# A two-layer decoder trunk on one core: rotary products read straight from PSUM, and weight halves of the sparse-attention stage in a new order

**Profiler page.** The page is one execution under the profiler, slowest core; times in us unless marked ns, Lnnn a source line. Parts: engine busy times, 40 slices in busy tenths (PEclk is TensorE's granted clock), DMA queues, the critical chain, the costliest instruction groups (busy, mean ns, idle before and its releaser), DMA issues.

```text
span 2352.1 us, 30551 instructions
## 1 busy us (share of the span) xinstructions
PE 2324.5 (99%) x11559; PEld 1961.3 (83%) x11559; DVE 1575.2 (67%) x2075; ACT 1132.9 (48%) x1560; POOL 34.4 (1%) x79
## 2 busy tenths in 40 slices
PE   9999999999999999999999999999999999999998
PEld 8899988888888888888888887788888888888886
DVE  6767785676666666755588758867766666666556
ACT  5446655554434444444465446566444444444443
POOL 1000000100000000000000000000000000000001
PEclk9999999999999999999999999999999999999999
DMA  7555442845555565655547653254655555565553
GB/s 271 193 183 197 162 144 90 316 133 197 193 187 193 195 196 195 226 189 193 196 162 239 213 178 105 93 197 163 206 189 194 196 196 182 196 229 197 196 192 111
DMA packets 180486, 440.03 MB, mean 187 GB/s; under 512 B 7352, under 2 KB 19776, under 8 KB 166064
## 3 DMA queue, kind: packets, MB, share of 16 engines
q1 hardware_dynamic: 177456, 424.70, 53.7%
q0 software_dynamic: 2368, 13.13, 1.5%
q10 hardware_dynamic: 576, 1.05, 0.1%
HBM read 436.74 MB, written 2.11 MB: 187 GB/s over the span
## 4 chain that ended last, share of the span: by engine, by line
PE 90%; DVE 6%; ACT 3%; issue 1%; POOL 0%; DVEq 0%; ACTq 0%; POOLq 0%
PE bank L2045 27%; PE bank L2047 26%; PE bank L2046 26%; PE bank L2058 4%; PE bank L2059 2%; DVE w_lo L1254 2%; PE bank L2383 1%; ACT w_hi L708 1%; ACT yt L783 1%; PE bank L2606 0%; PE bank L2355 0%; PE bank L2107 0%; ACT xt_both L794 0%; PE bank L2329 0%; DVE sm L1919 0%
## 5 line engine op out<-in xcount | busy, mean ns | idle before, releaser
L1254 DVE TENSOR_TENSOR w_lo<-raw,w_hi 128x1024 fp32r<-128x1024 f32 x765 | 929.9, 1224 | 663.3 <-ACT w_hi L708 659.8
L708 ACT ACTIVATE w_hi<-raw 128x1024 fp32r<-128x1024 f32 x765 | 806.4, 1060 | 1005.4 <-PE bank L2047 920.5
L2045 PE MATMUL bank<-w_hi,xt_both 128*128 128x512 f32 x1888 | 740.4, 392 | 9.5 <-DVE w_lo L1254 7.5
L2047 PE MATMUL bank<-w_hi,xt_both 128*128 128x512 f32 x1888 | 735.0, 389 | 0.0
L2046 PE MATMUL bank<-w_lo,xt_both 128*128 128x512 f32 x1888 | 734.8, 389 | 0.0
L2045 PEld LDWEIGHTS bank<-w_hi,xt_both 128*128 128x128 f32 x1888 | 354.5, 188 | 86.5 <-issue 8.2
L2047 PEld LDWEIGHTS bank<-w_hi,xt_both 128*128 128x128 f32 x1888 | 354.3, 188 | 74.2
L2046 PEld LDWEIGHTS bank<-w_lo,xt_both 128*128 128x128 f32 x1888 | 354.6, 188 | 71.6
L2045 PE MATMUL bank<-w_hi,a_hi 128*128 128x512 f32 x664 | 258.3, 389 | 0.0
L2046 PE MATMUL bank<-w_lo,a_hi 128*128 128x512 f32 x664 | 258.3, 389 | 0.0
L2047 PE MATMUL bank<-w_hi,a_lo 128*128 128x512 f32 x664 | 258.3, 389 | 0.0
(11 more groups left out here) (343 smaller groups left out, 1795.9 us busy)
## 6 DMA issues: line engine op xcount, KB each, us to landing
raw<-in_ffn_w_in_dram SPq DMA_DIRECT2D x176, 1024.0 KB, 5.0
raw<-in_ffn_w_out_dram SPq DMA_DIRECT2D x88, 1024.0 KB, 4.9
raw<-in_hy_w_in_dram SPq DMA_DIRECT2D x53, 1024.0 KB, 5.1
raw<-in_nsa_w_in_dram SPq DMA_DIRECT2D x41, 1024.0 KB, 5.1
raw<-in_hy_w_out_dram SPq DMA_DIRECT2D x16, 1024.0 KB, 5.1
raw<-in_nsa_w_out_dram SPq DMA_DIRECT2D x16, 1024.0 KB, 5.0
raw<-in_cmp_w_k_dram SPq DMA_DIRECT2D x4, 1024.0 KB, 6.8
raw<-in_cmp_w_v_dram SPq DMA_DIRECT2D x4, 1024.0 KB, 5.7
```

The source lines that it names most:

```text
L708: act.activation(weights_of(h)[0], half_of(h), ACT.Copy).then_inc(w_hi_ready, 1)
L1254: dv.tensor_tensor(lo, src, hi.bitcast(F32), ALU.subtract).then_inc(w_lo_ready, 1)
L2045: pe.matmul(dst, l_hi, r_hi, start=start, stop=False, skip_group_check=shared)
L2047: return pe.matmul(dst, l_lo, r_hi, start=False, stop=stop, skip_group_check=shared)
```

**Starting point.**

- median of 3 runs: 2353.69 us (2352.36 to 2355.77)
- the profiled execution: its own time: 2353.84 us
- the profiled execution: span of the profile: 2352.1 us
- TensorE busy: 2324.5 us, 99% of the span
- VectorE busy: 1575.2 us, 67%
- ScalarE busy: 1132.9 us, 48%
- mean granted clock of TensorE: 0.999

**Reference program.**

```python
q, k_c, v_c, k_s, v_s, k_w, v_w, gates = split(x @ w_in)      # 16 query heads, 4 key/value heads, head width 128
q, k_s, k_w = rope(q), rope(k_s), rope(k_w)                     # x*cos + turned(x)*sin
k_cmp, v_cmp = compress(k_c), compress(v_c)                     # blocks of 32 through a small MLP
o = g0*attend(q, k_cmp, v_cmp) + g1*attend(q, k_s, v_s, selected blocks) + g2*attend(q, k_w, v_w, window)
y = o @ w_out
```

**Modification.** ScalarE's staging copy is gone: `rope_in`, `rope_stage` and its six calls are removed. VectorE's `rope` waits for the chunk itself, reads its six products' first operand from the two banks, and raises `pair_free` with its last product. The wait that was on a message to itself is now on `pair_free`. Its add (L1867) and its place in VectorE's order stay.

In the attention loop the halves stand in a new order. VectorE makes three low parts between `scaled(g, 1)` and `compressed_lo(g, 1)` instead of two (one ahead of the `early_split` of group 2), has all of `branch_lo(g, 1)` in one piece, and has no half between `scores(g + 1, 0)` and `scaled(g + 1, 0)`. ScalarE makes three high parts ahead of `heads_out(g, 0)` instead of two, and has all of `branch_hi(g, 1)` in one piece with no half inside. The number of halves in a group is eight as before. The TensorE program, SyncE's and GpSimd's are untouched.

```diff
-        rope_in = yt_flat[:, 0:1024].rearrange("p (t n) -> p t n", t=NT)
...
-        FA, n_fa = {("rope", 0): 26}, 26
+        FA, n_fa = {}, 23
...
-                told([("rope", g + 1)] + [("scores", g + 1, 0, b) for b in range(3)])
+                told([("scores", g + 1, 0, b) for b in range(3)])
...
-            def rope_stage(c, n_for):
-                b = chunk_in(c)
-                act.wait_ge(for_act, n_for)
-                for t in range(NT):
-                    ins = act.activation(rope_in[:, t, :], b[t][:, :], ACT.Copy)
-                ins.then_inc(pair_free[c % 2], 1)
...
             act.wait_ge(for_pe, FP[("blocks", 1)])
-            rope_stage(C["kvk"], 23)
             halves(8)
...
             ins.then_inc(v_hi_ready, 1)
-            rope_stage(C["kv"], 24)
             halves(8)
...
             halves(8)
-            rope_stage(C["q"], 25)
             halves(3)
...
                 exps(g, 1, (2,))
-                halves(2)
+                halves(3)
                 heads_out(g, 0)
...
                 compressed_hi(g, 1)
-                if g < NG - 1:
-                    rope_stage(C["q"] + g + 1, FA[("rope", g)])
-                branch_hi(g, 1, 0)
+                for b in range(2):
+                    branch_hi(g, 1, b)
                 if g == NG - 2:
                     for kt in range(2, 4):
                         early_split("out1", kt)
-                halves(1)
-                branch_hi(g, 1, 1)
...
             def rope(c):
 
-                chunk_staged(c)
-                for t in range(NT):
-                    v = rope_in[:, t, :].rearrange("p (h d) -> p h d", h=4)
+                for t, b in enumerate(chunk_in(c)):
+                    v = b[:, :].rearrange("p (h d) -> p h d", h=4)
...
-                to_act(ins)
-                dv.wait_ge(for_act, n_act[0])
+                ins.then_inc(pair_free[c % 2], 1)
+                chunk_staged(c)
                 dv.tensor_tensor(rope_a, rope_a, rope_b, ALU.add).then_inc(for_pe, 1)
...
                 if g == NG - 1:
                     for kt in range(8, EARLY["out1"]):
                         early_split("out1", kt)
+                halves(1)
                 if g == NG - 2:
                     for kt in range(2):
                         early_split("out1", kt)
                 halves(2)
                 compressed_lo(g, 1)
                 if g < NG - 1:
                     rope(C["q"] + g + 1)
-                branch_lo(g, 1, 0)
+                for b in range(2):
+                    branch_lo(g, 1, b)
...
                 halves(1)
-                branch_lo(g, 1, 1)
                 if g < NG - 1:
                     turned_q(g + 1)
...
                 if g < NG - 1:
                     scores(g + 1, 0)
-                halves(1)
-                if g < NG - 1:
                     scaled(g + 1, 0)
                 halves(2)
```

**Outcome.** The kernel needs nearly the same time, 0.31% more.

The changed kernel takes 2361.13 us (median of 8 runs, 2358.88 to 2362.91), the kernel before 2353.71 (8 runs, 2351.87 to 2355.77). The ratio is 1.0031, with a 95% interval from 1.0022 to 1.0040: slower by 7.4 us. The profiled execution took 2361.56 us, with a span of 2359.8, 7.7 more than before.

The account below looks back on a forecast made before the run. TensorE, busy 99% of the span, was taken as the bound. Terms 3.9 - 1.67 - 1.67 + 2.1 + 0.65 = +3.3 us on the 2353.69 median gave 2357.0, plus 2.0 for the clock: 2359.0 us, range 2355.0 to 2363.0.

Parts of the forecast that it names:

- case A: The forecast itself: both waits for VectorE's products bind and the clock falls; 2359.0 us, to 2362 with two full falls; chance 0.5.
- The products: VectorE's six `rope` products, read from banks instead of SBUF: stay at 2.63 us for six, zero change.
- Gate 1: TensorE's chunk 44 waits for VectorE's products of chunk 42, behind eight low parts: +3.9 us, a stall of 4.9 us.
- The other chunks: Chunks 44 and 46 to 48: TensorE does not wait for their products; zero.
- Groups 0 and 1: Attention loop, weight half f: its low part is now ready in time, so TensorE's stall goes; -1.67 us in each group.
- Gate 2: Group 2, half d (`out1`) waits for chunk 49's last product: d +3.95 us, stall 5.7, net +2.1 at the query transposes.
- rival C: The waits for products do not bind and the stalls at f go: faster, 2349.1 us or below; chance 0.07.
- Group 3: ScalarE's third high part stands ahead of its four splits, so the low part of d comes later: +0.65 us.
- The clock: TensorE's clock may fall at the two new stalls: 0 to 2.5 us a fall, taken as 1.3, 2.0 in all.
- Case B: Both waits for products bind but the clock stays up: 2357.0 us; chance 0.3.

Follow-up runs that it names:

- s42: The changed kernel with ScalarE's copy put back for chunk 42 alone; 2354.87 us, ratio 1.0010.
- six: The changed kernel with VectorE's products of chunk 42 after six low parts instead of eight, the other two behind the add; 2358.30 us, ratio 1.0021.
- s_both: The changed kernel with ScalarE's copy put back for chunks 42 and 49; 2350.53 us, ratio 0.9987.
- order_only: The kernel before with the new order of the halves alone, all six ScalarE copies kept; 2350.92 us, ratio 0.9988.
- best: s_both with group 2's output-tile splits ahead of the probabilities' low parts, and group 3's third ScalarE half behind its splits; 2348.70 us, ratio 0.9978.
- warm2: The changed kernel with 19 and 22 small unused matmuls on TensorE inside its two long waits; 2357.34 us, ratio 1.0015.
- six_best: The changed kernel, no copies, with the moves of six and best, and group 2's products straight behind the first split; 2353.80 us, ratio 0.9999.
- s49: The changed kernel with ScalarE's copy put back for chunk 49 alone; 2356.54 us, ratio 1.0015.
- direct_only: The changed kernel with the halves in the order of before, so direct reads alone; 2362.78 us, ratio 1.0038.

**Why the prediction was right, and where it was off.**

The forecast was 2359.0 us, with slower by more than 0.2% as the likeliest outcome; 2361.1 lies in the range, in case A, and the change is slower by 0.31%. By its steps:

- *The products* cost the same from the banks. The groups by form of the changed kernel, 1300 to 1580 us:

```profile
L1848 DVE TENSOR_TENSOR yt<-bank,yt 128x512 f32<-128x512 f32 x12 | 8.2, 683 | 0.4 <-PE bank L2032 0.3
L1850 DVE TENSOR_TENSOR yt<-bank,yt 128x256 f32<-128x256 f32 x12 | 4.9, 412 | 0.0
L1849 DVE TENSOR_TENSOR yt<-bank,yt 128x256 f32<-128x256 f32 x12 | 4.9, 412 | 0.0
```

  683 and 412 ns, against 686 and 417 from SBUF. The forecast went by this. The 65 ns that the Trainium skill ("VectorE: DVE Perf Modes", the TRN2 errata section) would add to each are not there; the trace decides.
- *Gate 1*: 3.9 forecast, 3.98 measured, with the stall of 4.9 us at 4.85. The six products took 2.60 us in place of 2.63. Shown by s42 and by six.
- *The other chunks*: zero. s_both against order_only, 0.4 us apart, bears it out.
- *Groups 0 and 1*: 1.67 forecast, 1.69 and 1.70 measured; e to the transposes takes 5.57 us in group 0. The stall of 0.3 us that I counted as coming back at the outputs did: TensorE waits 0.3 us for a low part of the probabilities in each of the four groups (L1951, 1.3 us in all), where the trace of before has one such wait.
- *Gate 2*: stall 5.7 forecast and 5.66 measured; d later by 3.95 forecast and 3.90 measured. The net of 2.1 holds in the sum, apart from the clock. What I had not seen is that f hides a second late step, the split; it shows only when the gate is gone (s_both), and it makes rival C's 2349.1 us too low by 1.2 for the order as it stands.
- *Group 3*: 0.65 forecast, 0.67 measured, with the splits late on ScalarE as reckoned; in best the wait there is 0.7 us again.
- *The clock* is the step that was off, the one term that was mis-sized. I took 1.3 us a fall and 2.0 in all; the profiled execution shows both falls, at 2.62 and 1.84 us, 4.46 together. The middle of the bounds was wrong: after the first stall TensorE worked 5.6 us at the lower level, about as long as at the program's start, and not half of that. The upper bound of 2.5 a fall was passed by 0.1. warm2 puts the falls' price at 3.8 us of the median. That the range still held the result is owed to its upper end, which allowed for two full falls. The Trainium skill's rule ("TensorE: Matmul & The Clock Gate", Part 1) held in kind: in the changed kernel the granted clock went from 1.00 to 0.5 in each of the two stalls, and back to 1.0 after 5.6 and 4.1 us of matmuls.
- *Small slips*: the waits by name in the earlier trace rows's stretch add up to 9.8 us, not about 8; and by the chances given to the rivals, "same" is 0.43 and "slower" 0.50, where 0.40 and 0.53 are stated. Neither changes the forecast.

The base of 3.3 us, without the clock, compares with 7.73 - 4.46 = 3.27, so the two gates and the gains at f were right in mechanism and in size. Case B, the clock staying up, did not occur in the profiled execution, and the mean granted clock was 0.995 to 0.997 in all eight runs of the changed kernel.

**What to carry to other kernels.**

When an engine takes over a read that frees a buffer, the price is not the read but its place in that engine's order: list what stands ahead of it, and find who waits for the buffer. A copy by an engine with time to spare is worth keeping if it releases TensorE earlier, even if it looks like work done twice. A stall of the matmul engine can cost more than its length, since the clock can fall in it or just behind it; here the falls cost 4.5 us in the profiled execution, beside 7.9 us for the two gates.

**What the runs showed of the hardware that was not expected.**

In the changed kernel the clock fell while TensorE stood still, in stalls of 4.85 and 5.66 us. A fall can also come after the stall is over. In six the stall was 2.59 us and the clock fell 0.3 us behind it; in six_best the stalls were 2.60 and 2.23 us and the falls came 1.1 and 0.5 us behind. Stalls of 1.7 us left it at 1.0 (s_both, best).

The same stall does not always cost the same. In s49 the stall ahead of chunk 44 is 4.85 us as in the changed kernel, from 1314.96 to 1319.81, but the windows of its trace are these:

```profile
1316.00:1321.00 5.00, 1.19 (x3) 1.00 (x4) 4.97 (x10) 0.78 (x1) 0.00 (x0) 0.90 1.05 385
1321.00:1324.00 3.00, 3.00 (x9) 2.32 (x9) 1.15 (x2) 0.00 (x0) 0.00 (x0) 0.60 0.43 108
```

By these shares the clock was low for about 3.4 us, from 1320.0 to 1323.4, all of it after the stall; in the changed kernel it was low for 6.8 us, from 1321.2 to 1328.1. This profiled execution, of 2353.77 us, is one of the two fastest of s49: two runs, at a mean granted clock of 0.998, took 2353.5 and 2353.8 us, and nine, at 0.997, took 2356.3 to 2357.7. In s42 three runs at 0.996 took 2357.8 us and eight at 0.997 took 2354.3 to 2355.2. So in these two kernels the slower runs are those with the lower mean clock; a fall that lasts longer is the likely reason, but only one execution of each has a trace.

The clock also falls without a stall. Windows of order_only, in the DeltaNet stage of layer 0, which no kernel here touches:

```profile
366.00:369.50 3.50, 3.50 (x36) 3.16 (x37) 3.43 (x6) 2.10 (x7) 0.00 (x0) 0.78 0.62 249
369.50:373.00 3.50, 3.50 (x18) 2.59 (x18) 1.22 (x2) 0.46 (x1) 0.00 (x0) 0.73 0.00 0
```

The same stretch of s_both:

```profile
366.00:369.50 3.50, 2.95 (x47) 2.75 (x45) 2.52 (x3) 3.21 (x9) 0.00 (x0) 1.00 0.90 304
369.50:373.00 3.50, 3.50 (x25) 2.73 (x25) 2.58 (x4) 0.94 (x2) 0.00 (x0) 1.00 0.00 0
```

No wait of TensorE near there is longer than 0.6 us. The granted clock of 0.50 to 0.78 appears in the profiles of order_only, direct_only and six, and in none of the other nine. Whether such falls make up part of the spread of some 3 us among the runs of one kernel was not tested; the mean clocks of order_only's runs do not show it, as its two fastest are at 0.998 and runs at 0.999 are slower.
